# Projection and sampled stage of a hybrid decoder layer in one block, with the fox queries projected last

**Trace summary.** One profiled execution on the slowest core, in us unless ns is written; L12 is line 12 of the kernel. 1 busy time (PEld: TensorE's weight loads), 2 busy tenths in 40 slices (PEclk: granted clock), 3 DMA queues, 4 the chain that ended last, 5 costly groups with the idle time before them and its releaser, 6 DMA issues. The chain is left out here.

```text
span 1814.3 us, 35398 instructions
## 1 busy us (share of the span) xinstructions
PE 1720.4 (95%) x13557; PEld 1576.0 (87%) x13557; DVE 1008.4 (56%) x1892; ACT 724.4 (40%) x1439; POOL 300.9 (17%) x629
## 2 busy tenths in 40 slices
PE   8999999798897999999988999999999999999998
PEld 6999999676574888887867889999999999999998
DVE  4533342124354766666656567766666664666665
ACT  5101010222233777777766541233333332344343
POOL 3000015420503444353530000000000000000000
PEclk9999999899998999999998999999999999999999
DMA  5547976645999212120102232222222225131112
GB/s 142 189 131 190 227 223 118 198 141 176 307 327 283 71 40 68 28 79 24 72 1 82 94 122 71 72 83 94 71 71 71 96 81 218 62 123 48 45 46 102
DMA packets 146082, 212.63 MB, mean 117 GB/s; under 512 B 23994, under 2 KB 102249, under 8 KB 145859
## 3 DMA queue, kind: packets, MB, share of 16 engines
q1 hardware_dynamic: 114114, 143.36, 24.9%
q0 software_dynamic: 16480, 52.41, 9.6%
q10 hardware_dynamic: 15328, 14.72, 3.4%
HBM read 163.11 MB, written 51.49 MB: 118 GB/s over the span
## 5 line engine op out<-in xcount | busy, mean ns | idle before, releaser
L196 PE MATMUL psum<-h_parts,down_hi 128*128 128x352 f32 x528 | 171.6, 325 | 5.9 <-DVE h_parts L3316 4.3
L196 PE MATMUL psum<-x_hi,w_hi 128*128 128x352 f32 x528 | 170.6, 323 | 1.3 <-issue 1.3
L197 PE MATMUL psum<-h_parts,down_hi 128*128 128x352 f32 x528 | 170.5, 323 | 0.0
L198 PE MATMUL psum<-h_parts,down_lo 128*128 128x352 f32 x528 | 170.5, 323 | 0.0
L197 PE MATMUL psum<-x_lo,w_hi 128*128 128x352 f32 x528 | 170.4, 323 | 0.0
L198 PE MATMUL psum<-x_hi,w_lo 128*128 128x352 f32 x528 | 170.4, 323 | 0.0
L196 PE MATMUL psum<-hf_hi,op_hi 128*128 128x264 f32 x576 | 163.5, 284 | 0.6 <-DVE silu L3297 0.6
L198 PE MATMUL psum<-hf_hi,op_lo 128*128 128x264 f32 x576 | 163.5, 284 | 0.0
L197 PE MATMUL psum<-hf_lo,op_hi 128*128 128x264 f32 x576 | 163.3, 284 | 0.0
L2159 ACT ACTIVATE probs<-psum,neg_max 128x640 f32<-128x640 f32 (+7 forms) x192 | 139.8, 728 | 20.1 <-DVE neg_max L2302 10.6
L2083 PE MATMUL psum<-ident,probs 128*128 128x128 f32 x848 | 129.1, 277 | 5.8 <-ACT probs L2159 4.3
(11 more groups left out here) (456 smaller groups left out, 4254.7 us busy)
## 6 DMA issues: line engine op xcount, KB each, us to landing
fox_ring<-in_cache_fox_kv SPq DMA_DIRECT2D x128, 256.0 KB, 5.4
zT<-z_stage SPq DMA_DIRECT2D x22, 528.0 KB, 4.5
w_ring<-in_w_in POOLq DMA_DIRECT2D x22, 512.0 KB, 5.6
down_ring<-in_w_ffn_down SPq DMA_DIRECT2D x44, 256.0 KB, 2.7
raw<-in_w_ffn_gate SPq DMA_DIRECT2D x9, 1024.0 KB, 7.8
raw<-in_w_ffn_up SPq DMA_DIRECT2D x9, 1024.0 KB, 5.5
h_dram<-stage POOLq DMA_DIRECT2D x8, 1056.0 KB, 6.0
nsa_page<-in_cache_nsa_kv POOLq DMA_DIRECT2D x64, 128.0 KB, 6.3
```

The source lines that it names most:

```text
L196: nc.tensor.matmul(dst, w_hi, x_hi, start=start, stop=False, skip_group_check=onto)
L197: nc.tensor.matmul(dst, w_hi, x_lo, start=False, stop=False, skip_group_check=onto)
L198: return nc.tensor.matmul(dst, w_lo, x_hi, start=False, stop=stop, skip_group_check=onto)
```

**Old kernel.**

| | us |
|---|---|
| median of 3 runs | 1817.66 |
| lowest and highest | 1813.97, 1817.69 |
| span of the profiled execution | 1814.3 |
| PE busy | 1720.4 (95%) |
| DVE busy | 1008.4 (56%) |
| ACT busy | 724.4 (40%) |
| POOL busy | 300.9 (17%) |

**Computes.**

```python
D_MODEL, SEQ, DEC_BATCH, DEC_SEQ, PAST_LEN, PAGE_SIZE = 1024, 1024, 8, 4, 1024, 128
HEAD_DIM, NSA_HEADS, FOX_HEADS, NSA_KV_HEADS = 64, 8, 8, 2
CMP_BLOCK, CMP_STRIDE = 32, 16

def project(h, w_in, b_gate, b_forget):
    z = jnp.einsum('btd,dc->btc', h, w_in)
    splits = np.cumsum(IN_SIZES)[:-1].tolist()
    q_n, k_c, v_c, k_s, v_s, k_w, v_w, g, q_f, k_f, v_f, f = jnp.split(z, splits, axis=-1)
    ...

def compress(k, pe, w1, w2):
    ...
    blk = jnp.concatenate([c[:, i:i + n_cmp] for i in range(r)], axis=2)
    blk = blk + pe[None, None, :, None, :]
    flat = jnp.transpose(blk, (0, 1, 3, 2, 4)).reshape(B, n_cmp, G, CMP_BLOCK * Dh)
    return jax.nn.gelu(flat @ w1) @ w2

# mixer_sample: the compressed keys and values come from the paged cache
    kc, vc, c_end, ovl, ksb, vsb = nsa_full_keys(cat(past_nsa[:, :, 0], k_c), cat(past_nsa[:, :, 1], v_c),
                                                 cat(past_nsa[:, :, 2], k_s), cat(past_nsa[:, :, 3], v_s),
                                                 cmp_pe, cmp_w1, cmp_w2)
```

**Change tried.** The block of stage B is opened before stage A is built, and stage A's instructions go into it, so that no meeting of all engines stands between them. In its place each engine waits for what it needs: GpSimd, ScalarE and VectorE for all stores of `zT` and `nat` (`projected`) before their first write of stage B, TensorE for the banks it writes. The fox queries are projected last, behind the fox keys and values. ScalarE issues the `w1` loads when the loop reaches the fox keys and values, and the 32 page loads of `chunks` together behind the last pair of these. GpSimd loads the sampled fox queries `q_fox` in stage B, behind the first selected pages, and the new fox keys in stage A; it reads the page numbers before it waits.

```diff
     loops = [dict(name="q_n", col=0, pairs=2, turn=False), dict(name="nsa_kv", col=512, pairs=2, turn=True),
-             dict(name="win_kv", col=1024, pairs=1, turn=True), dict(name="q_f", col=1304, pairs=2, turn=False),
-             dict(name="fox_kv", col=1816, pairs=4, turn=True)]
+             dict(name="win_kv", col=1024, pairs=1, turn=True), dict(name="fox_kv", col=1816, pairs=4, turn=True),
+             dict(name="q_f", col=1304, pairs=2, turn=False)]
...
-        build_a(nc, a, o, c, env)
         middle = root.enter_context(ExitStack())
         env["block"] = middle.enter_context(nc.Block())
+        env["z_copied"], env["turn_copied"], env["key_stored"] = sem("z_copied"), sem("turn_copied"), sem("key_stored")
+        env["zt_stored"], env["nat_stored"] = [sem(f"zt_stored{s}") for s in range(2)], [sem(f"nat_stored{s}") for s in range(2)]
+        build_a(nc, a, o, c, env)
         build_b(nc, a, o, c, env)
...
+def projected(eng, env):
+
+    for s in range(2):
+        eng.wait_ge(env["zt_stored"][s], 16 + 16 * (NZ // 2))
+        eng.wait_ge(env["nat_stored"][s], NAT_STORED[s])
...
-        block = ctx.enter_context(nc.Block())
+        block = env["block"]
...
-            for s in range(2):
-                sp.wait_ge(zt_stored[s], 16 + 16 * (NZ // 2))
-                sp.wait_ge(nat_stored[s], NAT_STORED[s])
+            projected(sp, env)
             sp.wait_ge(gf_stored, 64)
...
-                        pool.dma_start(q_fox[e * DH:(e + 1) * DH, :, p * 40 + e * TS:p * 40 + (e + 1) * TS],
-                                       zT[TILE["q_f"] + p, e * DH:(e + 1) * DH, T:N].rearrange("d (s t) -> d s t", t=TS)).then_inc(new_loaded, 16)
+                    pool.dma_start(k_new[:, 2:6, :], zT[TILE["fox_kv"]:TILE["fox_kv"] + 4, :, T:N].rearrange("n p t -> p n t")).then_inc(new_loaded, 16)
...
-                if l["name"] == "q_f":
-                    act.wait_ge(gf_stored, 64)
+                if l["name"] == "fox_kv":
                     for kv in range(2):
                         for half in range(2):
                             act.dma_start(w1[half * DH:(half + 1) * DH, kv], a["cmp_w1"][0, kv].rearrange("(t d) n -> d t n", d=DH)).then_inc(w1_loaded, 16)
+                    act.wait_ge(gf_stored, 64)
                     act.wait_ge(pages_loaded, 16)
-                    for b in range(4):
-                        load_sequence(act, a, pages, chunks, b, chunk_loaded[b // 2])
...
                 for i in range(l["pairs"]):
                     pair(i, [s for s in range(2) if l["n0"] + 2 * i + s in KEY_TILES])
+                if l["name"] == "fox_kv":
+                    for b in range(4):
+                        load_sequence(act, a, pages, chunks, b, chunk_loaded[b // 2])
...
-            pool.memset(chunksT[:, :, :, 4, :], 0.0).then_inc(cleared, 1)
-            pool.dma_start(k_new[:, 2:6, :], zT[TILE["fox_kv"]:TILE["fox_kv"] + 4, :, T:N].rearrange("n p t -> p n t")).then_inc(new_loaded, 16)
             pool.wait_ge(pages_loaded, 16)
             read_four(0)
+            pool.wait_ge(z_copied, NZ + 2)
+            projected(pool, env)
+            pool.wait_ge(env["key_stored"], 64 * len(KEY_TILES))
+            pool.memset(chunksT[:, :, :, 4, :], 0.0).then_inc(cleared, 1)
             load_nsa(0)
+            with nc.allow_non_contiguous_dma(reason="four tokens of a head"):
+                for h in range(H):
+                    p, e = h // 2, h % 2
+                    pool.dma_start(q_fox[e * DH:(e + 1) * DH, :, p * 40 + e * TS:p * 40 + (e + 1) * TS],
+                                   zT[TILE["q_f"] + p, e * DH:(e + 1) * DH, T:N].rearrange("d (s t) -> d s t", t=TS)).then_inc(new_loaded, 16)
...
                 before = B.before[job]
                 if before is not None:
                     ENG[B.engine[before]].wait(pe, ("ev", before))
+                else:
+                    pe.wait_ge(z_copied, NZ + 1 if B.bank[job] < 3 else NZ + 2)
+                    if B.bank[job] >= 6:
+                        pe.wait_ge(turn_copied, 2 + 3 * NTURN)
                 return psum[:, B.bank[job], :]
...
             def turn_positions():
                 pe.wait_ge(w2_loaded, 64)
+                pe.wait_ge(turn_copied, 2 + 3 * NTURN)
...
+            projected(act, env)
             for st in range(2):
                 for job, engine, _ in compress_jobs():
                     if engine == "A" and job[0] == "ct" and CT_TILES[job[1]][0] == st:
...
+            projected(dve, env)
             for st in range(2):
                 for job, engine, _ in compress_jobs():
                     if engine == "V" and job[0] == "ct" and CT_TILES[job[1]][0] == st:
```

More of the change, by code:

```diff
@@ L290, in build_a @@
         key_high, key_low = env["key_high"], env["key_low"]
-        key_high_set, key_low_set, key_stored = sem("key_high_set"), sem("key_low_set"), sem("key_stored")
+        key_high_set, key_low_set, key_stored = sem("key_high_set"), sem("key_low_set"), env["key_stored"]
         key_parts = env["key_parts"]
@@ L307, in build_a @@
         z_done = sem("z_done")
-        z_copied = sem("z_copied")
-        zt_stored = [sem(f"zt_stored{s}") for s in range(2)]
+        z_copied, turn_copied, zt_stored, nat_stored = (env[k] for k in ("z_copied", "turn_copied", "zt_stored", "nat_stored"))
         turned = sem("turned")
-        turn_copied = sem("turn_copied")
-        nat_stored = [sem(f"nat_stored{s}") for s in range(2)]
         gf_stored = sem("gf_stored")
@@ L767, in _ @@
                         pair(i, ahead=n + 2 < NZ, keys=[s for s in range(2) if n + s in KEY_TILES])
-LF_SEAM = {"q_n": (0, 0), "nsa_kv": (0, 1), "win_kv": (1, 0), "q_f": (1, 1)}
+LF_SEAM = {"q_n": (0, 0), "nsa_kv": (0, 1), "win_kv": (1, 0), "fox_kv": (1, 1)}
 def loop(eng, count, body):
@@ L943, in build_b @@
     zT, oT_dram, kc_dram, vc_dram = (env[k] for k in ("zT", "oT_dram", "kc_dram", "vc_dram"))
+    z_copied, turn_copied = env["z_copied"], env["turn_copied"]
     lf_loaded, w2_loaded, cleared, setup_loaded, new_loaded = (env[k] for k in ("lf_loaded", "w2_loaded", "cleared", "setup_loaded", "new_loaded"))
```

**Estimate beforehand.** TensorE was taken to bound the kernel. A seam of 15.6 us plus about 4 us of turns made 19.6 us against 23.1 us: 3.5 us saved, so 1814.2 us, range 1808 to 1821 us.

**Outcome.** The edit cost 0.91% of the run time.

The kernel after took 1832.95 us (median; 1832.10 to 1833.72). The kernel before took 1815.82 us beside it. The ratio is 1.0091 with a 95% interval of 1.0074 to 1.0108: 17 us slower. The profiled execution has a span of 1831.2 us against 1814.3 us.

What follows compares the result with a forecast made beforehand.

Steps and rivals of the forecast that it cites:

- the last turns: Turns of the last fox pair, 7.3 us in the seam: they move ahead of the fox queries and take about 4 us.
- The sum for the seam: From the end of the last projected product to the compression's first product: 1.6, 4.5 and 9.5 us, together 15.6 us.
- the last tile's eviction: First term of the seam, behind the last projected product: evicting that tile takes 1.6 us.
- 4.5 us for its store: Second term of the seam: the last zT store lands in 4.5 us, the page's median landing, before the compression's evictions.
- 9.5 us from the first eviction of the compression to its first product: Third term of the seam, at the cache transposes: this stretch stays 9.5 us as before, with TensorE's transposes hidden under it.
- their stall of 3.05 us: Idle time in the last fox pair's turns while ScalarE waits for nat stores: 3.05 us, left out of the turns' about 4 us.
- the 24.0 us in which the sampled queries landed: Landings of the small sampled loads, 24.0 us, said to coincide with ScalarE's nat wait; these loads now run under the fox queries.
- ScalarE's 26.61 us wait for a store of `nat`: ScalarE's nat copy waits 26.61 us, coinciding with the small sampled loads, which move under the fox queries, where no nat is stored.
- The 5.18 us of TensorE's idle time at the barrier: Idle time in the seam behind the last fox pair's turns: 5.18 us at the barrier, which the change removes.
- The prediction's way to a slower kernel: Under the fox queries, 4 MB burst and small loads delay the last store to 12 us, stalls lower the clock: about 1822 us.
- The 0.50 that the forecast read as the end of the seam: Granted clock of 0.50 at the seam's end: the transposes it slowed lie in an eviction-bound stretch, so nothing was counted.

**Why the prediction was wrong.**

**What it said.** It forecast 1814.2 us, 3.5 us saved: the barrier behind the projection goes, the last turns move ahead of the fox queries and lose a stall, and the seam, from the last projected product to the first product of the compression, becomes 15.6 us. The kernel took 1832.95 us against 1815.82 us, 1.0091 [1.0074, 1.0108].

**The main cause.** Sets of loads were put where the queue that issues them is needed for other work. (1) The four `w1` loads stand ahead of the first fox pair on ScalarE. Their issue took 19.13 us, TensorE stood 7.52 us for a turned row and then ran at a lower clock, and the pair cost 9.0 us more. With one `w1` load behind each pair the kernel took 1825.76 us, 7.2 us less. (2) The burst of 32 cache pages and the last 16 forget log loads run under the fox queries, together with the bias table and the small loads of GpSimd. There SyncE needed 41.53 us to issue the forget logs, against 17.21 us in their old place, and the `zT` stores behind them came late; ScalarE needed 60.18 us to issue the pages. The seam was 24.6 us instead of 15.6 us, which is the other 9.0 us. With GpSimd's loads moved away as well, the seam was 13.6 us, the forget logs took 17.66 us and the pages 38.26 us to issue. The kernel took 1820.49 us, still 1.0019 [1.0009, 1.0028] of the kernel before, as the bias table held up a store in its new place.

**The step that failed in the sum.** The sum for the seam was 1.6 us for the last tile's eviction, 4.5 us for its store and 9.5 us from the first eviction of the compression to its first product. Measured they were 9.8, 4.6 and 10.2 us. The failed term is the first: it took VectorE to be ready for the last tile, and put the wait at nothing. VectorE stood 25.33 us for the stores of the two tiles before, which SyncE issued only from 328.41 us, behind the 16 forget log loads, and which took 7.7 and 8.7 us to land. The store of the last tile, which the forecast was worried about, landed in 4.2 us. The turns were sized right: about 4 us forecast, 3.8 us measured (a step of 15.33 us with turns against 11.54 us without), and their stall of 3.05 us did go away (the last fox pair's longest wait for ScalarE was 0.3 us). So the stretch of turns and seam, 22.9 us before and 19.6 us in the forecast, became 28.4 us.

**What was left out of the sum.** The move of the `w1` loads had no term at all, though it was in the diff: the loop's first act at the fox keys is now 19 us of issues, on the engine that must copy the turned rows. Before, the same 19.19 us stood under the fox queries, which give ScalarE nothing to do. The issue of the 32 pages had no term either. Before it took 43.16 us there, and nobody waited for it but ScalarE's first key part. Nor had the forget logs, which moved with the order of the projection.

**A row read for another.** The forecast gave the 24.0 us in which the sampled queries landed as those of small loads. They stand behind the bias table of 1.5 MB on GpSimd's queue. In the kernel after the table landed at 323.3 us, 36.0 us behind its issue, and seven of these eight loads from 325 us on; with the table elsewhere their median was 3.9 us. And it used this row, and ScalarE's 26.61 us wait for a store of `nat` beside it, only as a reason why the turns would be better off elsewhere, not as the state in which the fox queries' stores would run.

**The barrier.** The 5.18 us of TensorE's idle time at the barrier were counted as removed. One block alone, in the old order, took 1.0014 [1.0005, 1.0024] of the time before, 2.6 us more: its first eviction came at 328.33 us, with the barrier at 328.84 us, and 1.5 us sooner when both are counted from the issue of the last store of `nat`. Both wait for that store. For the most part the barrier was where the wait was seen, not what caused it.

**The other side.** The prediction's way to a slower kernel was the burst and the small loads meeting the stores under the fox queries, with 12 us for the last store and 1822 us in all. The place and the company of loads were right; the store was not, as the last one landed in 4.2 us and the two before it came late. It missed the `w1` loads, all that is slower had a chance of 0.15, and the range ended at 1821 us.

**The clock.** Between the first fox pair and the compression it fell twice, and both times it followed a stall of TensorE: to 0.63 behind the 7.52 us stall of the first pair, where about 1.5 us of the 9.0 us are work at the lower level (an estimate, 9.0 less 7.52), and to 0.52 at 338 to 344 us behind the 8.34 us stall, under transposes whose evictions wait for the last store anyway. 1.00 is the upper of the clock's two levels and 0.50 the lower; a window between them holds some of both. The 0.50 that the forecast read as the end of the seam is the idle time at the barrier, 323 to 328 us; from 328 to 338 us it was 0.85.

**One set of DMA engines.** With GpSimd's loads beside them the same 32 pages took ScalarE 62.16 us to issue and the same 16 forget logs took SyncE 41.07 us; without them it was 38.26 and 17.66 us. The Trainium skill, page "DMA: Bandwidth & Descriptors", section "Issuing engines are not separate DMA queues", states that DMAs issued from different engines run on the same 16 DMA engines and interleave, and these runs agree. The same section calls the time of a sequencer on issuing usually small beside the transfer. Here it was not: in the kernel after ScalarE's queue stood 60.18 us in 32 issues, 1.9 us each, beside a median of 5.5 us from issue to landing, and the measurement decides. The section "Measured (HBM→SBUF, 128 partitions, SWDGE, issued from GpSimd)" of that page of the Trainium skill has the rule that transfers under 64 KB are descriptor-dominated. The 8 KB loads of the sampled queries agree where nothing large stood before them: 3.9 us each, an estimate of 2 GB/s from these two numbers.

**What stays open.** The landings point at the bias table as what slows the stretch, but no run moved it alone. No run had both the forget logs behind the stores and GpSimd's loads elsewhere, and none was faster than the kernel before, so it is not shown that the 3.5 us can be had. Whether ScalarE's order or the traffic of four loads at once made the first pair's loss was not separated. That one block alone is slower comes with the late clearing of `chunksT` by GpSimd, for which TensorE waited 4.05 us; why it was so late is explained only in part.

**What to carry to other kernels.**

Price a moved load twice: for its bytes, and for the time that its queue stands in the issue, read from the rows of the stretch where it will stand, not from the page's median. Here eight cache pages cost 10.5 us of issue in one stage and 24.3 us in the next. Then ask what stands behind it on the same queue: a store that is issued late keeps its buffer, and the engine that fills the buffer waits. And before a barrier is counted as a gain, look at what the last engine to reach it was waiting for: where that is a store that the next stage needs too, the wait stays when the barrier goes.

**What the runs showed of the hardware that was not expected.**

- A stretch's transfers can be slow for every queue while the DMA engines look no busier: 105 GB/s at a share of 0.70 with GpSimd's bias table and small loads, 208 GB/s at 0.74 without them. GB/s beside the share shows it, the share alone does not.
- A small load's time to landing can be that of a large one ahead of it on its queue: 24.1 us for 8 KB behind a table of 1.5 MB, 3.9 us with the table elsewhere.
- An issue is not a fixed price. Sixteen forget log loads of 4 KB took 17.66 us of SyncE's queue in one kernel and 41.53 us in another, and 32 pages took 38.26, 43.16, 60.18 and 62.76 us of ScalarE's, by what else ran. Four `w1` loads took 19.13 us together and 3.4 us one by one.
- Taking away one of two delays that stand side by side can gain nothing: with the forget logs issued behind the stores VectorE's wait for a store fell from 25.33 to 11.24 us, but TensorE then waited 8.96 us for a cache page, and the time was 1.0093 [1.0075, 1.0111] of that before, against 1.0091 of the kernel after.
